# A conditioning projection with ada_w as the moving operand in four column groups, inside a four-layer GLA and neighbourhood-attention kernel

### Which function is being tuned?

```python
def adaln(cond, w, b):
    m = jax.nn.silu(cond) @ w + b          # w (1024, 3072)
    return jnp.split(m, 3, axis=-1)        # shift, scale, gate
...
    for i in range(DEPTH):                 # 4 layers
        sh_l, sc_l, gt_l = adaln(cond_lat, ada_w[i], ada_b[i])
        sh_c, sc_c, gt_c = adaln(cond_ctx, ada_w[i], ada_b[i])
        h_lat = x * (1 + sc_l) + sh_l
        h_ctx = ctx * (1 + sc_c) + sh_c
        y_lat, y_ctx = (gla_layer if i % 2 == 0 else na_layer)(h_lat, h_ctx, ...)
        x = layer_norm(ALPHA * x + gt_l * y_lat, ln_g[i], ln_b[i])
        ctx = layer_norm(ALPHA * ctx + gt_c * y_ctx, ln_g[i], ln_b[i])   # not after the last layer
```

### What does the change do?

The roles of the operands are swapped. A group is now 256 columns of `ada_w`, 12 groups per layer. `ada_rows(g)`: the conditioning vectors (padded with zeros to 32 columns, `ccp`) are stationary, 256 columns of `ada_w` move; the 8 feature blocks are dealt over four column groups of the array (output partitions 32c to 32c+31), two accumulated in each. ScalarE copies the 128x256 result to `rows`. `ada_sums(g)`: a second product adds up the four partial rows with a selector: for shift and scale, `rows` is stationary and `sel` (2 columns) moves, which gives columns; for the gate, a wide selector is stationary and `rows` moves, which gives the sum on all partitions, and VectorE adds the bias rows that two new DMAs per layer have put into `gtb`. `gate` and `gdiag` go. A unit is `ra` (rows) or `rb` (sums), one per GLA iteration (0 to 24) and one per four tiles in NA. One load is 1 MB (rows of 1 KB), into one buffer after the start. At the start the `ada_w` groups are dealt over SyncE's and ScalarE's queues ahead of x, the exponential comes first on ScalarE, and GpSimd holds layer 0's weights until the fifth group is multiplied.

```diff
-        def col(g, pa):
-            l, j = ada_cols[g]
+        def ada_rows(g, pa):
             pe.wait_ge(d_ada[ada_slot(g)], g)
-            pe.wait_ge(v_cond, 2)
-            for k in range(KC):
-                ins = e.matmul(pa[:, 2 * j:2 * j + 2], lhsT=ada_buf(g)[:, k, :], rhs=ccs[:, k, :], start=k == 0, stop=k == KC - 1)
-            ins.then_inc(*p_col(g))
-
-        def gate(l, part, pa):
...
-            for jj in range(4):
-                pe.wait_ge(v_gd, l, part, jj)
-                e.matmul(pa[:, jj * 128:(jj + 1) * 128], lhsT=onesf, rhs=gdiag[:, jj, :], start=True,
-                         stop=True).then_inc(*p_gate(l, part, jj))
+            pe.wait_ge(v_cond, 3)
+            for r in range(2):
+                for c in range(4):
+                    k = 4 * r + c
+                    ins = e.matmul(pa[32 * c:32 * c + 32, 0:256], lhsT=ccp[:, k, :], rhs=ada_buf(g)[:, k, :], start=r == 0, stop=r == 1)
+            ins.then_inc(*p_ra(g))
+
+        def ada_sums(g, pa):
+            l, j = ada_groups[g]
+            pe.wait_ge(a_row, g)
+            for i in range(2):
+                if j < 8:
+                    ins = e.matmul(pa[:, 2 * i:2 * i + 2], lhsT=rows[:, g % 2, i * 128:(i + 1) * 128], rhs=sel, start=True, stop=True)
+                else:
+                    ins = e.matmul(pa[:, i * 256:(i + 1) * 256], lhsT=selw[i], rhs=rows[:, g % 2, :], start=True, stop=True)
+            ins.then_inc(*p_rb(g))
...
-                for _ in range(2):
-                    if ada:
-                        u.append(ada.pop(0))
+                if ada:
+                    u.append(ada.pop(0))
...
-                elif i % 4 >= 2 and ada:
+                elif i % 4 == 2 and ada:
                     ex.append(ada.pop(0))
...
     # ScalarE
+        def ada_rows(g, pa):
+            act.wait_ge(p_ra, g)
+            if g >= 2:
+                act.wait_ge(p_rb, g - 2)
+            e.activation(out=rows[:, g % 2, :], in_=pa[:, 0:256], func=AF.Copy).then_inc(*a_row(g))
...
+        act.wait_ge(d_ccs, 0)
+        e.activation(out=cct[:, :, :], in_=ccs[:, :, :], func=AF.Exp, scale=-1.0).then_inc(*a_cond(0))
+        for g in range(1, 4, 2):
+            e.dma_start(out=ada_buf(g), in_=ada_src(g)).then_inc(*d_ada[ada_slot(g)](g, by=16))
         e.dma_start(out=lncol[:, :, :, :], in_=lncol_d).then_inc(*d_lnc(0, by=16))
+        for g in range(8):
+            ada_rows(g, ps[g % 4])
+            if g in (1, 3):
+                e.dma_start(out=ada_buf(g + 4), in_=ada_src(g + 4)).then_inc(*d_ada[ada_slot(g + 4)](g + 4, by=16))
+        for t in range(1, 11, 2):
+            e.dma_start(out=x0[t], in_=xin[tk(t), :]).then_inc(*d_xt[t](-1, t, by=16))
...
     # VectorE, ada_sums: two bias additions, to mcol (shift, scale) or
+                    dve.wait_ge(d_gb, l)
+                    g_ = gtb[:, i, (j - 8) * 256:(j - 7) * 256]
+                    ins = e.tensor_tensor(out=g_, in0=pa[:, i * 256:(i + 1) * 256], in1=g_, op=ALU.add)
...
     # GpSimd, layer 0
+                pool.wait_ge(p_ra, 4)
...
     # SyncE
+        def gate_bias(l):
+            if l:
+                sp.wait_ge(v_y, l - 1, NT - 1, 1)
+            for cond in range(2):
+                e.dma_start(out=gtb[:, cond, :], in_=adabr_d[l, 2 * D:3 * D].partition_broadcast(128)).then_inc(*d_gb(l, by=16))
...
+        e.dma_start(out=ccs[:, :, :], in_=cc_d).then_inc(*d_ccs(0, by=16))
+        e.dma_start(out=adab[:, :], in_=adab_d).then_inc(*d_adab(0, by=16))
         e.dma_start(out=cst[:, :], in_=cst_d).then_inc(*d_cst(0, by=16))
+        for g in range(0, 8, 2):
+            if g >= 4:
+                sp.wait_ge(p_ra, g - 4)
+            e.dma_start(out=ada_buf(g), in_=ada_src(g)).then_inc(*d_ada[ada_slot(g)](g, by=16))
+        for t in range(0, 11, 2):
+            e.dma_start(out=x0[t], in_=xin[tk(t), :]).then_inc(*d_xt[t](-1, t, by=16))
```

More of the change, by code:

```diff
@@ L664, in na_unit @@
                 ins.then_inc(*p_u(l, p, b))
-            elif kind == "col":
-                col(p, ps_u)
-            elif kind == "gate":
-                gate(l, p, ps_u)
+            elif kind == "ra":
+                ada_rows(p, ps_u)
+            elif kind == "rb":
+                ada_sums(p, ps_u)
         def na_unit_free(l, unit):
@@ L682, in na_unit_free @@
                 pe.wait_ge(a_u, l, *unit[1:])
-            elif kind == "col":
+            elif kind == "ra":
+                pe.wait_ge(a_row, unit[1])
+            elif kind == "rb":
                 pe.wait_ge(v_col, unit[1])
-            elif kind == "gate":
-                pe.wait_ge(a_gate, l, unit[1])
         def na(l):
@@ L778, in tensor_engine @@
         pe.wait_ge(d_cst, 0)
[L779 to L782 removed]
+        for g in range(9):
+            if g < 8:
+                if g >= 4:
+                    pe.wait_ge(a_row, g - 4)
+                ada_rows(g, ps[g % 4])
+            if g:
+                if g > 4:
+                    pe.wait_ge(v_col, g - 5)
+                ada_sums(g - 1, ps[4 + (g - 1) % 4])
         pe.wait_ge(v_sc1, 0)
[L784 removed]
+        pe.wait_ge(v_col, 7)
         for q in range(NQ):
@@ L944, in na_unit @@
                              func=AF.Copy).then_inc(*a_u(l, *unit[1:]))
-            elif kind == "gate":
-                gate(l, unit[1], ps_u)
+            elif kind == "ra":
+                ada_rows(unit[1], ps_u)
         def na(l):
@@ L1052, in scale1 @@
                 e.tensor_tensor(out=hB[:, :, :], in0=hB[:, :, :], in1=mcol[:, l % 2, 0:8, :], op=ALU.add).then_inc(*v_sc1(l))
-        def gate(l, part):
-            cond, half = part // 2, part % 2
-            for jj in range(4):
-                j = half * 4 + jj
-                dve.wait_ge(v_col, jobs[l][7][1])
-                if part:
-                    dve.wait_ge(p_gate, l, part - 1, jj)
-                elif l:
-                    dve.wait_ge(p_gate, l - 1, 3, jj)
-                e.tensor_scalar(out=gdiag[:, jj, :], in0=ident, scalar1=mcol[:, l % 2, 16 + j, cond:cond + 1], scalar2=None,
-                                op0=ALU.mult).then_inc(*v_gd(l, part, jj))
         def to_hT(l, q):
@@ L1209, in na_unit @@
                                        op1=ALU.mult).then_inc(*v_g(l, *unit[1:]))
-            elif kind == "col":
-                col(unit[1], ps_u)
-            elif kind == "gate":
-                gate(l, unit[1])
+            elif kind == "rb":
+                ada_sums(unit[1], ps_u)
             elif kind == "sc1":
-                scale1(unit[1], jobs[l][-2][1])
+                scale1(unit[1], scales_of(unit[1])[-1])
         def na_out(l, p, g):
@@ L1317, in vector_engine @@
         dve.wait_ge(v_cond, 1)
-        e.tensor_tensor(out=ccs[:, :, :], in0=ccs[:, :, :], in1=cct[:, :, :], op=ALU.mult).then_inc(*v_cond(2))
-        for g in range(16):
-            col(g, ps[g % 8])
-        scale1(0, 15)
+        e.memset(ccp[:, :, :], 0.0).then_inc(*v_cond(2))
+        dve.wait_ge(v_cond, 2)
+        e.tensor_tensor(out=ccp[:, :, 0:2], in0=ccs[:, :, :], in1=cct[:, :, :], op=ALU.mult).then_inc(*v_cond(3))
+        for g in range(8):
+            ada_sums(g, ps[4 + g % 4])
+        scale1(0, 7)
         for q in range(NQ):
```

158 lines of the change are left out of this document (74 added, 84 removed).

### What did one profiled run look like?

One profiled execution on the slowest core, in us unless ns is written; L12 is line 12 of the kernel. 1 busy time (PEld: TensorE's weight loads), 2 busy tenths in 40 slices (PEclk: granted clock), 3 DMA queues, 4 the chain that ended last, 5 costly groups with the idle time before them and its releaser, 6 DMA issues.

```text
span 3042.5 us, 65921 instructions; the slowest of 8 cores (3022.3 to 3042.5 us)
## 1 busy us (share of the span) xinstructions
PE 2414.2 (79%) x21892; PEld 1807.3 (59%) x22032; DVE 1780.8 (59%) x3927; ACT 1545.1 (51%) x3270; POOL 1181.8 (39%) x943
## 2 busy tenths in 40 slices
PE   2886888778588998888586778888786988888864
PEld 2765777564366776666444567676544766666631
DVE  0234544667546656777493444456593677777757
ACT  0234545675444545666364345456663456566633
POOL 1023544577811022221086234446595122222129
PEclk9987878998798889999598777789897898899878
DMA  8342323233645666553455414140355546555344
GB/s 194 92 98 63 84 70 80 46 64 124 153 84 98 105 118 100 92 86 60 94 165 122 112 49 91 56 84 22 70 175 118 98 80 102 82 86 88 59 112 169
DMA packets 491146, 292.54 MB, mean 96 GB/s; under 512 B 329856, under 2 KB 444864, under 8 KB 490816
## 3 DMA queue, kind: packets, MB, share of 16 engines
q1 hardware_dynamic: 365072, 241.89, 32.7%
q0 software_dynamic: 108672, 37.96, 11.3%
q10 hardware_dynamic: 17072, 8.48, 1.1%
HBM read 215.06 MB, written 36.70 MB: 83 GB/s over the span
## 4 chain that ended last, share of the span: by engine, by line
PE 44%; issue 15%; POOL 14%; DVE 10%; ACT 7%; DMA 6%; ACTq 2%; DVEq 1%; POOLq 0%; SPq 0%
PE psum L655 7%; PE psum L647 7%; PE psum L471 6%; POOL arena L1508 6%; PE psum L549 5%; PE psum L741 3%; DMA arena<-arena 3%; DVE t L1259 3%; PE psum L556 3%; POOL arena L1510 3%; PE psum L714 2%; PE psum L569 2%; PE psum L727 2%; DVE t L1254 2%; ACTq L1018 2%
## 5 line engine op out<-in xcount | busy, mean ns | idle before, releaser
L968 ACT ACTIVATE arena<-t,nm 128x832 bf16<-128x832 f32 (+1 forms) x544 | 512.6, 942 | 404.1 <-DVE nm L1254 245.6
L1468 POOL TENSOR_TENSOR arena<-arena 128x512 bf16<-128x512 f32 (+1 forms) x72 | 86.8, 1206 | 1035.8 <-DVE arena L1231 1035.8
L1254 DVE CUSTOM_DVE_ANT_0 t<-psum,arena 128x832 f32<-128x832 f32 x416 | 391.2, 975 | 83.4 <-PE psum L714 78.5
L655 PE MATMUL psum<-arena,hT 128*128 128x128 bf16 x4480 | 306.5, 232 | 2.6 <-ACT UT L926 2.5
L647 PE MATMUL psum<-hT,arena 128*128 128x512 bf16 (+1 forms) x1138 | 276.1, 393 | 40.8 <-DMA arena<-na_w_in 25.8
L556 PE MATMUL psum<-arena,hT 128*128 128x256 bf16 x2304 | 294.9, 288 | 16.1 <-DVE lnb L1114 15.5
L770 PE MATMUL psum<-arena,UT 128*128 128x512 bf16 x1090 | 259.0, 394 | 58.4 <-DMA arena<-w_out 36.9
L655 PEld LDWEIGHTS psum<-arena,hT 128*128 128x128 bf16 x4480 | 282.3, 105 | 19.4 <-issue 13.0
L556 PEld LDWEIGHTS psum<-arena,hT 128*128 128x128 bf16 x2304 | 232.4, 103 | 63.5 <-issue 22.2
L471 PE MATMUL psum<-ccs,adaW 128*128 128x2 f32 x1344 | 202.5, 284 | 65.3 <-DVE ccs L1318 57.2
L741 PE MATMUL psum<-arena 128*128 128x64 bf16 (+1 forms) x3520 | 223.8, 202 | 21.5 <-DMA arena<-arena 21.4
(11 more groups left out here) (132 smaller groups left out, 4492.7 us busy)
## 6 DMA issues: line engine op xcount, KB each, us to landing
adaW<-ada_w SPq DMA_DIRECT2D x80, 512.0 KB, 4.5
xs<-arena SPq DMA_DIRECT2D x54, 512.0 KB, 2.9
arena<-natab SPq DMA_DIRECT2D x32, 640.0 KB, 5.9
xt<-xs SPq DMA_DIRECT2D x35, 512.0 KB, 4.3
lnb<-rope SPq DMA_DIRECT2D x32, 512.0 KB, 5.3
xt<-xt SPq DMA_DIRECT2D x128, 128.0 KB, 2.3
arena<-na_w_in POOLq DMA_DIRECT2D x64, 256.0 KB, 5.7
arena<-xin SPq DMA_DIRECT2D x22, 512.0 KB, 6.1
```

Of the source, the lines that this page charges most:

```text
L655: ins = e.matmul(ps_u[:, i * 128:(i + 1) * 128], lhsT=hT[:, k, tk(t)], rhs=Wp[:, 4 * (p % 2) + w, k, :], start=k == 0, stop=k == KC - 1)
L968: e.activation(out=E[:, 2 * hp + (n + 1) % 2, 0:cols], in_=Sx[:, hp, 0:cols], func=AF.Exp, scale=-1.0, bias=nm[:, (n + 1) % T, hp:hp + 1], ...
L1254: e.tensor_tensor_reduce(out=Sx[:, hp, c0:c0 + m], in0=S[hp][:, c0:c0 + m], in1=tab[:, 2 * (p % 2) + hp, tc:tc + m], scale=1.0, scalar=3.0 ...
```

### How long did it take before?

| | us |
|---|---|
| runs | 3056.97, 3049.56, 3053.83 (median 3053.83) |
| the profiled execution | 3044.04, span 3042.5 on the slowest core |
| spans of the cores | 3022.3 to 3042.5 |
| start, to the first matmul of layer 0 | 0 to 145 |
| GLA mixers (layers 0, 2) | 145 to 695, 1629 to 2190 |
| NA mixers (layers 1, 3) | 813 to 1495, 2310 to 2930 |
| output projections and norms | the rest |

### What was expected?

It took TensorE's conditioning products in the mixers and a serial start, with a 90 us DMA floor, as the bounds. Terms -57 - 88 - 29 + 8 = -166 gave 2878 from the profile, 2888 against the median; range 2840 to 2975.

### What happened to the run time?

Change in run time: -5.3%.

The changed kernel takes 2890.91 us (median of four runs, 2881.14 to 2901.66) beside 3053.26 for the kernel before, measured with it: ratio 0.9469, 95% interval 0.9431 to 0.9507, 162 us shorter. The forecast was 2888. Runs in which one die ran at a lower granted clock than the other are left out of every median and ratio here.

A forecast was written before the change was run, and what follows sets the result against it.

The forecast's parts named there:

- The sum: Whole kernel: start -57, GLA layers -88, NA layers -29 and gate bias +8 make -166 us; chance 45%.
- the rival with four groups at once: Row units: all four column groups run together, 0.9 us a unit; sum -200, 2854 us; chance 20%.
- Price of a product: An `ra` unit of 16 records takes 2.0 us, double at the slower level; bounds 0.9 and 3.6.
- The drain that was put at nothing: TensorE's drain at a tiling change: charged nothing; 0.27 us twice in 40 units would add 22 us.
- The price in the sum: Effect of a unit's price on the total: -200 with four at once, -66 in sequence (2988 us, chance 12%).
- Start: Until layer 0's first matmul: 87 to 88 us instead of 145.01, so -57; 5 us more for odd x tiles.
- The floor of 90 us: Start: the DMA queues' shares together take 90 us, the floor for any reordering.
- GLA layers: Layers 0 and 2: 69 us taken out, 25 charged for new units, net -44 each, -88 for two.
- The 60% charged: GLA layers: of 41 us of new units put in, 60% is charged, 25 us, as units fill short waits.
- The rival in which the loop keeps its pace: GLA loop: L1114's chain takes over and TensorE idles longer; -15 a layer, sum -108, 2946 us; chance 17%.
- NA layers: Layers 1 and 3: -17 and -12, together -29, with 4 and 1 us charged for 1 MB loads before transposes.
- Gate bias: Layer starts: eight 512 KB loads on SyncE's queue slow the landing of weights, +8 us (0 to 15).

The follow-up runs named there:

- e2: The changed kernel with all eight products of a row unit on one column group, one after the other: 2931.32 us, ratio 0.9582.
- e7: The kernel before with only the changed kernel's order of first transfers, column units kept: 2994.8 us, ratio 0.9835.
- e5: The kernel before without its gate units, gates left out of the result (`gtb` holds ones): 2994.07 us, ratio 0.9828.
- e6: The changed kernel with two units in a GLA iteration instead of one (one in the first): 2867.95 us, ratio 0.9421.
- e4: The changed kernel without any `ada_w` load after the ninth group, so later columns are stale: 2835 us.
- e3: The changed kernel with the `ada_w` loads after the start issued on ScalarE's queue instead of SyncE's: 2849.03 us, ratio 0.9317.
- e8: The kernel of e3 with the two gate bias loads moved to ScalarE's queue at the layer's first product: 2851.49 us, ratio 0.9354.
- e12: The changed kernel with SyncE issuing the next `ada_w` block two tiles later in the NA mixers: 2843.8 us, ratio 0.9325.

### Why was the prediction right, and where not?

*The sum* was -166 and is -142 between the profiles, -161 in the medians of the cores, -162 between the medians of the runs. By the medians of the cores each stage came within 10 us of its term. Inside the stages pieces that were off fell on both sides, and the time was met partly by luck: the product cost what the rival with four groups at once had, and that rival's sum was 2854.

*Price of a product.* This step failed: not 2.0 us but 1.07 (1.93 at the slower level, against 4.0). The argument that the two records of one fp32 product must follow each other on their group before the next product starts was wrong, and the rival's 0.9 nearly right: the records of four groups start side by side. The drain that was put at nothing does exist, but is small. Two pairs of rows in layer 0 show it, the transposes ahead of a product on 32 columns, and ahead of a sum on the full array:

```profile
413.87 0.61 PE L626 MATMUL psum<-identb,arena 128*128 128x128 bf16 x8
414.41 1.07 PE L481 MATMUL psum<-adaW,ccp 128*32 128x256 f32 x16
...
434.92 0.61 PE L626 MATMUL psum<-identb,arena 128*128 128x128 bf16 x8
435.37 0.56 PE L489 MATMUL psum<-cstb,rows 128*128 128x2 f32 x4
```

The product starts 0.54 us after the first transpose and the sum 0.45 after it: 0.09 us for the change of shape, and the starts behind a product show as much for the way back (0.31 us from its last set, where its sets lie 0.22 apart). The Trainium skill ("TensorEngine Tiling (Array Packing)", Key Properties) says that a change of tiling mode drains TensorE, and the trace agrees. The half-height rows, which were read as showing no gap, have the same step: from L655 to L714 the start takes 0.15 us, and from L655 to the full-height L727 0.06. For 40 units that is some 8 us of TensorE's time, not the 22 of the estimate.

*The price in the sum* failed too, in the other direction. The forecast made it decide between -200 and -66; e2, with products in sequence, came out at 2931, not 2988. In GLA a short unit costs its turn at a bank, in the start the transfers hold. Only the NA layers paid for it, and there it may be SyncE's longer wait that they paid for.

*Start.* -57 foreseen, -51.2 measured. The floor of 90 us from the earlier trace rows held (95.4% of 95 us is 90.6), the sums ended at 49 as forecast at 48. The 6 us were lost where x stands behind `ada_w`: 12.93 us of wait where 5 were put. By e7 the order is nearly the whole of it.

*GLA layers.* -44 each foreseen; -43.9 and -46.3 measured. The 19 us for gate waits and gate products were right: e5 has -19.8 and -22.5, though the 2.1 us put for a gate part stand in no row (its products were busy 27.2 us in 16 parts, 1.7 each). Twelve pairs of `col` at 4 us are 48, not the 50 put. The 60% charged for the work put in was right in sum and wrong in kind, a turn of about 2 us rather than a share of TensorE's time; so placing the units was worth 11 us in the two layers (e6), and the prediction didn't weigh it. The rival in which the loop keeps its pace fell: iterations got shorter by what left TensorE.

*NA layers.* -17 and -12 foreseen, -14.8 and -21.1 measured. In layer 3 the gate units alone were worth 11.8 us (e5) where 4 were put. Without any load (e4) the gains would be 56.0 and 25.9; the 1 MB loads, charged at 4 and 1 us more than the old ones, hold back 37 and 3 (e3) to 41 and 5 (e4). The earlier trace rows had the wait behind such a load, and the text named it as what could go wrong; it weighed the load alone, not SyncE's wait for the product ahead of it, which delays the transpose without any byte moved. How much of that the kernel before paid as well is open, so how far two errors cancel here is too.

*Gate bias.* +8 foreseen, +13.1 in the three heads. e8 takes 13.1 out of them, back to the 372.5 us of before (372.6), and gains nothing in all, as the NA mixers grow by as much: the loads cost as much in either place.

*What brought the 162 us,* each alone: the order of the first transfers 52 (e7), the gate units' end 53 (e5), and about 57 left for the products and sums in the mixers, which no run has alone. The stages fit that: of the 126 us that the four mixers lost, e5 has 63. Were it shared otherwise among the three, these runs would not show it. Where the loads are issued holds another 42 to 47 us (e3, e12) that the change didn't take.

### What carries over to other kernels?

Ask of each instruction put into an in-order queue what stands behind its wait: a wait for a product on the queue that also issues transposes cost about 40 us here, and moving the issue two tiles later or to the engine that frees the buffer took it away. The kernel before had that wait too, mostly off its chain, so look for such waits again after a change. A unit in a loop with a fixed rotation of banks can cost its turn even when empty; here short units in pairs cost less than spread ones. Read a stage on all cores before explaining a difference: the slowest core's row was 11 us off in one mixer and 22 in another. And a transfer that starts earlier pays only if what it shares the queues with starts later.

### What did the runs show of the hardware?

Sixteen fp32 records (eight products of 32 stationary columns and 256 moving ones) took 3.64 us on one column group and 1.07 on four. Each change between the full array and a tile of 32 columns or 64 rows put about 0.09 us between two starts of TensorE. A 1 MB load landed in a median of 6.3 us, and a transpose issued 0.5 us behind it in 6.80, where the median was 2.9. Over eight iterations, six of them with two long fp32 columns, the granted clock was 0.82; with short units it was 0.89, and over four iterations without units 0.88.
